# Four-layer encoder on eight cores: spatial bias added on VectorE, later transposes, the last layer's input norms turned by DMA, and a per-tile ending

**Profiler page.** How to read it: one execution, slowest core, us unless ns; L and a number is a source line. 1 busy time by engine, 2 the same in 40 slices (tenths; PEclk the granted TensorE clock), 3 DMA queues, 4 the chain that set the end, 5 groups by cost and what they waited for, 6 DMA issues and landing times.

```text
span 3393.1 us, 59762 instructions; the slowest of 8 cores (3375.9 to 3393.1 us)
## 1 busy us (share of the span) xinstructions
PE 3156.7 (93%) x17968; PEld 1513.1 (45%) x17968; DVE 1809.5 (53%) x4384; ACT 1402.5 (41%) x2399; POOL 89.6 (3%) x184
## 2 busy tenths in 40 slices
PE   4699999999999999999998999999999989898998
PEld 2244444444444444444444454444544444444443
DVE  3434454545353545445466475665757566665741
ACT  2323332424242424242455463644646364554631
POOL 1100000000000000000000000000000000000000
PEclk8799999999999999999999999999999999999999
DMA  9996888899787868686966877868776565757543
GB/s 200 184 230 215 205 222 204 219 207 231 188 220 184 229 180 230 180 233 169 272 196 157 258 192 204 226 173 264 207 217 201 180 208 161 224 150 224 173 153 123
DMA packets 224994, 686.43 MB, mean 202 GB/s; under 512 B 58864, under 2 KB 84720, under 8 KB 221936
## 3 DMA queue, kind: packets, MB, share of 16 engines
q1 hardware_dynamic: 214672, 589.81, 56.4%
q0 software_dynamic: 10016, 92.81, 18.3%
HBM read 699.74 MB, written 140.59 MB: 248 GB/s over the span
## 4 chain that ended last, share of the span: by engine, by line
PE 68%; DMA 11%; DVE 8%; ACT 6%; issue 5%; SPq 1%; DVEq 0%; ACTq 0%; POOL 0%; POOLq 0%
PE PS L689 23%; PE PS L702 20%; PE PS L672 19%; DVE U L1107 3%; PE PS L791 2%; ACT U L917 2%; PE PS L711 2%; ACT junk L823 2%; ACT hs L850 2%; PE PS L812 2%; DMA U<-rb 1%; DMA w_half<-mslot 1%; DMA xslot<-w 1%; DMA h<-h_kept 1%; DMA h_kept<-h 1%
## 5 line engine op out<-in xcount | busy, mean ns | idle before, releaser
L702 PE MATMUL PS<-mslot,hidT 128*128 128x512 bf16 x4608 | 1101.4, 380 | 7.1 <-DMA mslot<-w 7.0
L689 PE MATMUL PS<-hnM,mslot 128*128 128x512 bf16 x4608 | 1087.7, 382 | 6.8 <-DMA mslot<-w_half 4.1
L689 PEld LDWEIGHTS PS<-hnM,mslot 128*128 128x128 bf16 x4608 | 445.1, 98 | 498.9 <-issue 22.4
L702 PEld LDWEIGHTS PS<-mslot,hidT 128*128 128x128 bf16 x4608 | 440.7, 98 | 469.0 <-issue 15.1
L1107 DVE TENSOR_TENSOR U<-PS,U 128x512 f32<-128x512 f32 (+3 forms) x1024 | 454.4, 486 | 124.5 <-PE PS L791 73.3
L917 ACT ACTIVATE U<-U 128x512 bf16<-128x512 f32 x640 | 401.1, 629 | 230.2 <-DVE U L1107 208.0
L873 ACT ACTIVATE rtmp<-PS 128x512 bf16<-128x512 f32 x576 | 341.2, 592 | 366.7 <-PE PS L689 345.9
L1041 DVE TENSOR_TENSOR hidT<-rtmp 128x512 bf16<-128x512 bf16 x576 | 237.7, 423 | 421.2 <-ACT rtmp L873 417.0
L823 ACT ACTIVATE junk<-PS 128x512 bf16<-128x512 f32 (+1 forms) x216 | 159.5, 738 | 497.2 <-PE PS L702 282.7
L672 PE MATMUL PS<-xslot,actT 128*128 128x512 bf16 x1472 | 337.9, 383 | 19.2 <-DMA xslot<-w 16.1
L672 PE MATMUL PS<-hnX,xslot 128*128 128x512 bf16 x1152 | 275.3, 383 | 11.5 <-DMA xslot<-w 7.8
(11 more groups left out here) (67 smaller groups left out, 1803.0 us busy)
## 6 DMA issues: line engine op xcount, KB each, us to landing
mslot<-w_half SPq DMA_DIRECT2D x552, 512.0 KB, 6.4
xslot<-w_half SPq DMA_DIRECT2D x212, 512.0 KB, 6.6
w_half<-w POOLq DMA_DIRECT2D x140, 512.0 KB, 8.5
U<-rb SPq DMA_DIRECT2D x64, 640.0 KB, 5.8
h_kept<-h SPq DMA_DIRECT2D x56, 512.0 KB, 8.0
h<-h_kept SPq DMA_DIRECT2D x56, 512.0 KB, 9.2
mslot<-w POOLq DMA_DIRECT2D x24, 512.0 KB, 15.3
w_half<-mslot SPq DMA_DIRECT2D x24, 512.0 KB, 20.7
```

The lines of the kernel that those rows point to most:

```text
L689: i = pe.matmul(bank(upbank[k, j]), lhsT=w[:, kc, tcol(j % 2)], rhs=hnM[:, kc, :], start=(kc == 0), stop=(kc == 7))
L702: i = pe.matmul(bank(b), lhsT=hidT[:, j, tcol(t)], rhs=w[:, jj % 4, :], start=(j == 0), stop=(j == 31))
```

**Starting point.**

| what | us |
|---|---|
| median of 3 runs | 3399.05 (3390.27 to 3494.24) |
| the profiled execution: time | 3394.65 |
| its span on the slowest core | 3393.1 |
| TensorE busy | 3156.7 (93%) |
| VectorE busy | 1809.5 (53%) |
| ScalarE busy | 1402.5 (41%) |
| TensorE idle ahead of the transposes (L711), until ScalarE's `hs` (L850) | 108.0, in 75 places, the longest 19.2 |
| the 80 bias matmuls (L736): busy, mean of one | 31.2, 0.390 |
| the 1184 transposes (L711): busy, mean of one | 93.9, 0.224 |
| granted TensorE clock, mean of the core | 0.984 |

**Task.**

```python
for layer in range(4):
    g = norm_g[layer]
    if layer < 2:      # gMLP: uv = gelu(h @ w_in); u, v = split(uv); v = layer_norm(v)
                       #       gate = einsum('gij,bnjgd->bnigd', masked w_s, v) + b_s; (u * gate) @ w_out
        m = gmlp_spatial_gating(rms_norm(h, g[0]), ...)
    else:              # band attention, own chunk and 8 before it, one shared K/V for both layers
        m = chunk_band_attention(rms_norm(h, g[0]), ..., k_band, v_band, valid)
    h = h + rms_norm(m, g[1])
    f = square(relu(rms_norm(h, g[2]) @ w_up)) @ w_down
    h = h + rms_norm(f, g[3])
```

**Modification.** It does four things. The spatial bias `b_s` is no longer put into PSUM by a matmul of ones; it is loaded as float32, broadcast over the partitions, and VectorE adds it (`d_gate`) before it multiplies by `u`; the PSUM banks are then free after the add. The transposes of the second norm stand 0.5 unit later. For the last layer (k = 14 to 17) the input norm's transposes are DMA transposes from `hs` to `hnX`, issued by SyncE, and VectorE multiplies by the gain in place; the issue stands 0.9 unit ahead of where TensorE's transpose stood, the multiplication 0.6 unit later than before, and the mixers of items 15 to 17 begin one unit later. The last item's final norm is done for each tile as soon as its last matmul is done, where it was done for all four together after the last.

```diff
                 if s == 3:
                     out.append((at + 0.8, ("fsq", k, hf, t)))
+                    if hf and k == len(ITEMS) - 1:
+                        out += [(at + d, (kind, k, t)) for d, kind in ((1.81, "frt"), (1.82, "fin"), (1.83, "sth"))]
...
+    if where(k)[0] == 3:
+        steps = [(d + (0.6 if kind == "ev" else -0.9 if kind == "tr" else 0.0), kind, t) for d, kind, t in steps]
     return [(at + d, (kind, "x", k, t)) for d, kind, t in steps]
...
-                (a + 4.5, ("tr", "n", k, t)), (a + 4.6, ("ev", "n", k, t))]
+                (a + 5.0, ("tr", "n", k, t)), (a + 5.1, ("ev", "n", k, t))]
...
-    return attention_steps(k, start - 2.0 if k > 14 else start, 45.2)
+    return attention_steps(k, start - 1.0 if k > 14 else start, 45.2)
...
-    raw += [s for _, s in sorted(closing_steps(len(ITEMS) - 1), key=lambda s: s[0])]
...
-    bsz = U[:, 17408:18432]
-    ones = U[:, 18432:18560]
+    bsb = U[:, 17408:19456].bitcast(F32)
...
+                if kind == "tr" and step[1] == "x" and 13 < step[2] < HALO:
+                    _, ph, k, t = step
+                    sp.wait_ge(*a_hs.at(ph, k, t))
+                    sp.wait_ge(*p_q.at(k - 1, 7))
+                    sp.dma_start_transpose(out=hnX[:, :, tcol(t)], in_=hs[HSN[ph, k, t] % NHS][:, :]).then_inc(m_over[t], 16)
...
-                    pool.dma_start(out=bsz[0:1, :], in_=bs_d[l:l + 1, :]).then_inc(m_bs, 16)
+                    pool.dma_start(out=bsb[:, :], in_=bs_d[l:l + 1, :].partition_broadcast(128)).then_inc(m_bs, 16)
...
-                if kind == "tr":
+                if kind == "tr" and (step[1] == "n" or step[2] < 14 or step[2] == HALO):
...
-                    claim(4, (d_gmul, (k, t)))
-                    claim(5, (d_gmul, (k, t)))
+                    claim(4, (d_gate, (k, t)))
+                    claim(5, (d_gate, (k, t)))
                     for half in range(2):
-                        pe.matmul(bank(4 + half), lhsT=ones[:, :], rhs=bsz[:, half * 512:(half + 1) * 512], start=True, stop=False)
                         for g4 in range(4):
                             gi = 4 * half + g4
-                            i = pe.matmul(bank(4 + half)[:, tcol(g4)], lhsT=vn[:, t, tcol(gi)], rhs=wsT[:, gi, :], start=False, stop=(g4 == 3))
+                            i = pe.matmul(bank(4 + half)[:, tcol(g4)], lhsT=vn[:, t, tcol(gi)], rhs=wsT[:, gi, :], start=True, stop=True)
...
+                    if ph == "x" and 13 < k < HALO:
+                        hT = hnX[:, :, tcol(t)]
+                        dve.wait_ge(m_over[t], 16 * (k - 13))
+                        dve.tensor_tensor(out=hT, in0=hT, in1=gain(l * 32), op=ALU.mult).then_inc(*d_ev.tick(ph, k, t))
+                        continue
...
-                    dve.tensor_tensor(out=actT[:, :, tcol(t)], in0=twin(4).rearrange("p (g i) -> p g i", g=8), in1=uT[:, :, tcol(t)],
+                    if t:
+                        dve.wait_ge(*d_gmul.at(k, t - 1))
+                    dve.tensor_tensor(out=pnt[:, :], in0=twin(4), in1=bsb[:, :], op=ALU.add).then_inc(*d_gate.tick(k, t))
+                    dve.wait_ge(*d_gate.at(k, t))
+                    dve.tensor_tensor(out=actT[:, :, tcol(t)], in0=pnt[:, :].rearrange("p (g i) -> p g i", g=8), in1=uT[:, :, tcol(t)],
                                       op=ALU.mult).then_inc(*d_gmul.tick(k, t))
...
+                if kind == "frt":
+                    _, k, t = step
+                    c = cols("post", t)
+                    dve.wait_ge(*a_sq.at("fin", k, 1, t))
+                    dve.wait_ge(*d_copy.at(k, t))
+                    step_on(dve.tensor_tensor(out=c[:, 12:13], in0=stat[:, 192 + t:193 + t], in1=stat[:, 196 + t:197 + t], op=ALU.add))
+                    rsqrt1(c[:, 12:13], 1.0 / 1024, RMS_EPS, c, "fin", k, t)
+                    dve.wait_ge(*d_rs.at("fin", k, t))
                 if kind == "fin":
                     _, k, t = step
-                    r = stat[:, 204 + t:205 + t]
+                    r = stat[:, 204 + t:205 + t] if k < len(ITEMS) - 1 else cols("post", t)[:, 2:3]
```

More of the change, by code:

```diff
@@ L425, in emit @@
         m_turn = [sem(f"turn{t}") for t in range(4)]
+        m_over = [sem(f"over{t}") for t in range(4)]
         p_up, p_down, p_tr = mark("pe_up"), mark("pe_down"), mark("pe_tr")
@@ L436, in emit @@
         d_rs, d_ev, d_vn, d_gmul = mark("dve_rs"), mark("dve_ev"), mark("dve_vn"), mark("dve_gmul")
+        d_gate = mark("dve_gate")
         d_pn, d_padd, d_fin, d_fadd = mark("dve_pn"), mark("dve_padd"), mark("dve_fin"), mark("dve_fadd")
@@ L632, in _ @@
                         pool.wait_ge(*p_gate.at(k - 1, 3))
-                    else:
-                        pool.wait_ge(*d_set.at("start"))
                     pool.dma_start(out=wsT[:, :, :], in_=wsT_d[l].rearrange("p (g i) -> p g i", g=8)).then_inc(m_ws, 16)
-                    pool.dma_start(out=bsz[0:1, :], in_=bs_d[l:l + 1, :]).then_inc(m_bs, 16)
+                    pool.dma_start(out=bsb[:, :], in_=bs_d[l:l + 1, :].partition_broadcast(128)).then_inc(m_bs, 16)
                 if kind in ("up", "down", "gate", "out"):
@@ L678, in _ @@
                     pe.wait_ge(*a_set.at("ident"))
-                    pe.wait_ge(*d_set.at("start"))
                 if kind == "up2":
@@ L729, in _ @@
                     if t == 0:
-                        pe.wait_ge(m_bs, 16 * (where(k)[0] + 1))
                         pe.wait_ge(*d_set.at("mask", where(k)[0]))
                     pe.wait_ge(*d_vn.at(k, t))
-                    claim(4, (d_gmul, (k, t)))
-                    claim(5, (d_gmul, (k, t)))
+                    claim(4, (d_gate, (k, t)))
+                    claim(5, (d_gate, (k, t)))
                     for half in range(2):
-                        pe.matmul(bank(4 + half), lhsT=ones[:, :], rhs=bsz[:, half * 512:(half + 1) * 512], start=True, stop=False)
                         for g4 in range(4):
                             gi = 4 * half + g4
-                            i = pe.matmul(bank(4 + half)[:, tcol(g4)], lhsT=vn[:, t, tcol(gi)], rhs=wsT[:, gi, :], start=False, stop=(g4 == 3))
+                            i = pe.matmul(bank(4 + half)[:, tcol(g4)], lhsT=vn[:, t, tcol(gi)], rhs=wsT[:, gi, :], start=True, stop=True)
                     i.then_inc(*p_gate.tick(k, t))
@@ L847, in _ @@
                         prior = next(e for e, i in HSN.items() if i == n - NHS)
-                        act.wait_ge(*p_tr.at(*prior))
+                        if prior[0] == "x" and 13 < prior[1] < HALO:
+                            act.wait_ge(m_over[prior[2]], 16 * (prior[1] - 13))
+                        else:
+                            act.wait_ge(*p_tr.at(*prior))
                     r = cols(ph, t)[:, 2:3]
@@ L957, in _ @@
                 if kind == "start":
-                    dve.memset(bsz[:, :], 0.0)
-                    dve.memset(ones[:, :], 1.0).then_inc(*d_set.tick("start"))
                     dve.wait_ge(m_gT, 16)
@@ L1017, in _ @@
                         dve.wait_ge(*a_u.at(k, 7))
+                        dve.wait_ge(m_bs, 16 * (where(k)[0] + 1))
                     dve.wait_ge(*p_gate.at(k, t))
-                    dve.tensor_tensor(out=actT[:, :, tcol(t)], in0=twin(4).rearrange("p (g i) -> p g i", g=8), in1=uT[:, :, tcol(t)],
+                    if t:
[3 more added lines that the diff above has]
+                    dve.tensor_tensor(out=actT[:, :, tcol(t)], in0=pnt[:, :].rearrange("p (g i) -> p g i", g=8), in1=uT[:, :, tcol(t)],
                                       op=ALU.mult).then_inc(*d_gmul.tick(k, t))
@@ L1024, in _ @@
                     dve.wait_ge(m_gbX, 16 * (where(k)[0] + 1))
+                    if t == 0 and where(k)[0] < 2:
+                        dve.wait_ge(*d_gmul.at(k, 3))
                     dve.tensor_tensor(out=pnt[:, :], in0=twin(6), in1=gbX[:, :], op=ALU.mult).then_inc(*d_pn.tick(k, t))
```

**After the run.** The kernel now needs 0.68% more time.

The changed kernel takes 3411.56 us (median of 10 runs, 3405.21 to 3436.97), the kernel before 3396.07 us (10 runs beside it). The ratio is 1.0068, 95% interval 1.0041 to 1.0095: some 23 us slower, where 58 us faster was forecast. Four of the ten runs of the kernel before fell in a slower state; ratios, and the times of runs given further on, are from fast runs alone, which is why this ratio is larger than that of the two medians.

What follows compares the result with a forecast made beforehand. TensorE was taken to set the time, busy 3156.7 of 3393.1 us. Savings of 17 (bias), 7 (transposes), 23 and 5 (waits) and 6 (ending) made 58 us, from 3395 to 3337 us, range 3312 to 3367.

Steps and rivals of the forecast that it cites:

- the bias matmuls: Gate steps on TensorE: two bias matmuls per step taken out, 0.22 us each, 80 of them, about 17 us saved.
- the add on VectorE: Gate steps: one more add of 128x1024 each on VectorE, 53% busy, so nothing was counted for it.
- the later second-norm transposes: Second norm, half a unit later: matmuls fill TensorE's waits before transposes, about 1.3 us per item, 23 us over 18 items.
- the short waits: TensorE's short waits before the second norm's transposes: all of them were to be taken away.
- the long one: TensorE's long wait before a second-norm transpose: 0.9 us of it was to be taken away per item.
- the per-tile ending: Final norm at the kernel's end: three of four 1.93 us steps were to overlap with matmuls, 6 us saved.
- The step that decided: Last layer's 16 input transposes moved to DMA: about 7 us of TensorE saved, plus 5 us kept of 11 us waits.
- the landing time of 3.4 us: Last layer's input: a DMA transpose was taken to land 3.4 us after its issue.
- the stall of VectorE: Last layer: VectorE waits in order for transposes, holding up squares and ReLUs; 5 of 11 us kept.
- to have room: Whole kernel: DMA was taken to have room; no size of its own was given.
- the clock stay at its upper level: Whole kernel: TensorE's clock was taken to stay at its upper level; no size was given.
- The strongest way to the other side: Last layer: SyncE and VectorE stand at 16 transposes, 6 us each, 96 lost against 53 gained, about 3440 us; no separate chance.

**Why the forecast was wrong, and by how much each step.**

The main cause of the measured loss is the last layer's DMA transposes. With them alone in the kernel before, the time was 1.0143 times (1.0082 to 1.0204) that of before; with them alone taken out of the changed kernel, it was 0.9883 times (0.9838 to 0.9928). In the last layer TensorE waited 71.9 us in four places for the transposed input, and the layer took 798.3 us in place of 754.6. The transposes themselves cost 52 to 54 us there (798.3 against 746.7 us with and without them in the changed kernel, 808.2 against 754.6 in the kernel before); the rest of the change gave 8 us of it back. The last layer is timed between the ends of the second norms of items 13 and 17, median of 8 cores; "layers 0 to 2" below is from that of item 1 to that of item 13.

- The forecast took the bias matmuls at 0.22 us each, 17 us in all. Right: a gate step of TensorE went from 0.87 to 0.45 us, 17 us over 40 steps. That the add on VectorE would cost nothing was also right: TensorE waits at a gate for VectorE only in item 0, 6.1 us after the change and 6.9 before (core 1).
- It gave the later second-norm transposes 1.3 us per item, 23 us. The waits shrank from 0.40, 0.40 and 1.35 us in a usual item to one of 1.04, about 1.1 us per item and 19 us over all 18 (median of 8 cores). So the size was near, but not its parts: the short waits gave 0.8 us and the long one 0.3, where the forecast had 0.4 and 0.9. Bias and later transposes together, 40 us forecast, were 26 us in layers 0 to 2 (29 us with item 1 taken in) and 8 us in the last layer (754.6 to 746.7 us with TensorE's transposes there). The kernel that has them and not the DMA transposes was some 40 us faster than before. Part may have gone back: in layers 0 to 2 TensorE's waits for late MLP weights rose from 3.9 to 9.0 us (medians of 8 cores).
- It gave the per-tile ending 6 us, on the ground that three of the four tiles' final steps would overlap with matmuls. That failed: each tile brings its own rsqrt chain of about 2 us, so that a tile takes VectorE 3.9 to 4.3 us while the matmuls bring one every 1.73 us, and the last tile ends 14.8 us after the last matmul, where it was 14.3.
- The step that decided: the forecast let the transposes save 7 us of TensorE and half of 11 us of waits, with the landing time of 3.4 us taken from the attention's other transposes, and counted the stall of VectorE as 5 us given up. The measured effect has the other sign and is 52 us in that layer. It took the DMA engines to have room. At this place they had none: in the 10 us up to the first `hs` of each item they were busy 0.99 of the time in the kernel before. Those 3.4 us were for transposes issued with the DMA engines busy 0.44 of the 10 us before (median). Here each transpose was issued among 3.1 MB of key, value and bias loads. In item 17 on core 1 `hs` was ready at 3110.1 us of the span, the issue came at 3116.5, the landing 11.7 us after it. Then three things are in series: the fourth tile's `hs` waits for the first landing (in this kernel its rsqrt stands behind the first gain on VectorE, and with the gains set later it still waits, since it needs the buffer of the first); its own transpose and gain follow; and only then can the first projection start. The forecast asked what the stall would do to the MLP's squares and ReLUs, which are buffered, and not when the last tile would be there and when TensorE would want it: at 3118.2, from the 7.8 units that the list leaves for the norm. TensorE's transposes had been late too, but each of their waits was short (3.3 us at most in that layer on core 1, 23.6 us in all). Nor did the clock stay at its upper level, as the forecast had it: after such a wait the first matmuls ran at the lower one, and the projections' matmuls of that layer took 67.1 us in place of 60.5 (core 1).
- The strongest way to the other side was named in the forecast: both engines stand, SyncE until `hs` is there and VectorE at the gain, and 16 transposes cost TensorE 6 us each through late weights and banks, 96 us in all, for a time of 3440 us. VectorE did stand, 14 us at item 17's first gain. But SyncE was not early and waiting, it was late with the loads; and what came is not a small loss per transpose by weights and banks, but one wait of 18 us per item for the transposed input itself, 72 us. That the sum is near is luck. The forecast left this way out of its range, 3312 to 3367 us, and the measured 3411.56 us lies between the two.

Two cures that look right from the trace do little. With the attention's loads issued eleven units earlier the first transpose of an item landed in 5.9 us in place of 11.1 (medians) and TensorE's wait for the transposed input fell from 71.9 to 40.6 us, but the residual's load was then late (ScalarE's wait for it rose from 4.6 to 36.7 us) and the kernel still took 1.0021 times (1.0000 to 1.0041) the time before. With the transposes issued by ScalarE instead of SyncE, the loads untouched, the first was issued 6 us sooner and was still there only 17.5 us after `hs`, where it had been 17.2; ScalarE was held while it issued the next ones, and the kernel took 1.0129 times (1.0102 to 1.0156) the time before. So it is the loads under way at that time, and not the queue or the issuing engine alone, that make the first transpose late. How they do it, whether by the sharing of the DMA engines or by the transposes' small pieces, no run tells. Whether a fourth `hs` buffer, loads placed behind the transposes and a later projection together would make the DMA transposes pay was not tried.

The Trainium skill, "VectorE: DVE Perf Modes", section "The three transpose paths", has one 128x128 block at 390 ns on TensorE and 1309 ns by DMA. This case's traces have the same order, wider: a tile of eight blocks took 0.61 us on TensorE and 3.0 to 14.0 us by DMA from SyncE. TensorE's path also goes to PSUM, and the gain took VectorE the same 1.22 us from there as in place.

**What to carry to other kernels.**

A DMA's landing time holds for the traffic beside it: before a step is moved from a compute engine to a DMA, look at which loads are issued in the same microseconds, and follow the last tile through its buffers to the moment its consumer wants it. How busy the DMA engines are has to be read at that place and not from the mean. Here 0.45 us of TensorE was saved on each of four tiles, and 18 us were waited ahead of the one step that needs all four. When several savings are put in together, time a stretch between marks that both traces share: here 26 us were won and 44 lost, and the total showed neither.

**What was not expected of the hardware.**

- A DMA transpose of 256 KB landed 3.0 to 14.0 us after its issue from SyncE's queue and 3.1 to 26.4 us after it from ScalarE's (8 cores), beside loads of the same size and place. The first of an item took 11.1 us from SyncE and the fourth, issued some 15 us later, 3.1 us (medians). The transposes of the attention's output, from SyncE, stayed at 3.3 to 3.4 us (median) in every kernel.
- Issuing one held SyncE 1.22 us for the fourth tile of an item and 3.5 to 9.3 us for the first, right behind the loads. ScalarE was held 1.3 to 2.6 us by the first and 4.7 to 10.4 us by the second. On ScalarE that is time taken from the ReLUs: TensorE's waits for them came to 23.4 us in the last layer (core 1), where the change has none.
- An idle time of 19 us on TensorE was followed by matmuls at the lower clock level (8 in 3.51 us in place of 1.89), and with four such places the granted clock of the whole run was 0.973 in place of 0.984 (0.983 with TensorE's transposes back in the changed kernel).
